# Where the lag kernels of a chunked state-space stage are computed, and when its loads and tables are issued

## The edit

- The lag kernels come out of `leave`: `before` has 80 columns per group instead of 64, the last 16 being `first_in`, the input matrix of one step without a power. `outof` now has the powers 0 to 7 and `into` is one power higher, so that the same product serves both. The 32 separate products are gone; the lags are copied and transposed batch by batch, and `inside` runs one batch behind `leave`.
- The chunks of u of the first 24 groups are fetched at the page of step 8 of the projection into a place of their own, those of the last 8 groups at step 15, as before.
- The tables `outof` of powers 5, 6 and 7 are built at the start of `state_chunks` instead of beside the projection; power 8 falls away; `rate` is made batch by batch in `enter`.
- The last load of `y_rows` is issued in the next block, `head_norm`, and the load of a batch is a function `load_rows`.

```diff
+        outof = arena[:, 4096:8192].rearrange("p (g l c) -> p g l c", g=groups, l=chunk)
...
-        rate = arena[:, 16640:18688].rearrange("p (g n) -> p g n", g=groups)
-        chunks_in = qT[:, 4:8, :].rearrange("p a n -> p (a n)").rearrange("p (g n) -> p g n", g=groups)
+        early_chunks = arena[:, 17152:18688].rearrange("p (g n) -> p g n", g=24)
+        late_chunks = qT[:, 4, :].rearrange("p (g n) -> p g n", g=8)
+        late_powers = 5
         y_rows = qT[:, 4:8, :]
+        first_in = arena[:, 8192:8704].rearrange("p (g c) -> p g c", g=groups)
...
-            yield from turn(in_re, in_im, power_re[:, 0:8, :], power_im[:, 0:8, :], over(fr, 8), over(fi, 8), 8, groups)
+            yield from turn(in_re, in_im, power_re[:, 1:9, :], power_im[:, 1:9, :], over(fr, 8), over(fi, 8), 8, groups)
+            link(nc.vector.tensor_scalar(minus_fi, fi, gcol("sign"), -1.0, ALU.mult, ALU.mult))
...
-            for first, other, by_first, by_other, out, order in (
-                    (raw_b, other_b, in_re, in_im, into, [(7 - j, j) for j in range(8)]),
-                    (raw_c, other_c, power_re, power_im, outof, [(l, l) for l in range(9)])):
-                banked = [bank[7][:, 256 * j:256 * j + 256].rearrange("p (l g) -> p l g", l=8) for j in range(2)]
-                for to, x in zip(banked, (by_first, by_other)):
-                    link(nc.vector.tensor_copy(to, x[:, 0:8, :]))
-                    yield cost(256)
-                for l, at in order:
-                    c, d = (banked if l < 8 else (by_first, by_other))
-                    link(nc.vector.tensor_tensor(a, first, c[:, l, :][:, :, None].broadcast_to([P, groups, 16]),
-                                                 ALU.mult))
-                    yield cost(512)
-                    link(nc.vector.tensor_tensor(b, other, d[:, l, :][:, :, None].broadcast_to([P, groups, 16]),
-                                                 ALU.mult))
-                    yield cost(512)
-                    link(nc.vector.tensor_tensor(out[:, :, at, :], a, b, ALU.add))
-                    yield cost(512)
+            def by_channel(x):
+                return x[:, :, None].broadcast_to([P, groups, 16])
+            def three(first, other, by_first, by_other, out):
+                link(nc.vector.tensor_tensor(a, first, by_channel(by_first), ALU.mult))
+                yield cost(512)
+                link(nc.vector.tensor_tensor(b, other, by_channel(by_other), ALU.mult))
+                yield cost(512)
+                link(nc.vector.tensor_tensor(out, a, b, ALU.add))
+                yield cost(512)
+            banked = [bank[7][:, 256 * j:256 * j + 256].rearrange("p (l g) -> p l g", l=8) for j in range(2)]
+            for to, x in zip(banked, (in_re, in_im)):
+                link(nc.vector.tensor_copy(to, x))
+                yield cost(256)
+            for l in range(8):
+                yield from three(raw_b, other_b, banked[0][:, l, :], banked[1][:, l, :], into[:, :, 7 - l, :])
+            yield from three(raw_b, other_b, fr, minus_fi, first_in)
             link.eng.sem_inc(tables_made.sem, 1)
+            for to, x in zip(banked, (power_re, power_im)):
+                link(nc.vector.tensor_copy(to, x[:, 0:8, :]))
+                yield cost(256)
+            for l in range(late_powers):
+                yield from three(raw_c, other_c, banked[0][:, l, :], banked[1][:, l, :], outof[:, :, l, :])
...
-            link(nc.vector.tensor_copy(rate, mag8[:, :, None].broadcast_to([P, groups, n_chunks])))
-            link(nc.vector.memset(rate[:, :, 0:1], 0.0))
-            yield 3.5
...
+                    if then is not None:
+                        then(sp)
...
+        def load_rows(sp, b):
+            sp.wait_ge(y_kept[b].sem, y_kept[b].at(16))
+            for g in range(8):
+                sp.dma_start(y_rows[16 * g:16 * g + 16, b, :].rearrange("p (i n) -> p i n", i=chunk),
+                             y_dram[:, :, 8 * b + g, :].rearrange("i o n -> o i n")).then_inc(y_in.sem, 16)
...
-            before = arena[:, 0:2048].rearrange("p (g n) -> p g n", g=groups)
-            ends = [arena[:, 8704 + 512 * b:9216 + 512 * b] for b in range(3)] + [hT[:, 6, :]]
+            before = arena[:, 0:2560].rearrange("p (g n) -> p g n", g=groups)
+            ends = [hT[:, 6, :]] + [arena[:, 17152 + 512 * b:17664 + 512 * b] for b in range(3)]
+            rate = hT[:, 7, :].rearrange("p (g n) -> p g n", g=batch)
+            wide = n_chunks + 16
...
-                            load(b - 1)
-                    load(batches - 1)
+                            load_rows(sp, b - 1)
...
+                        if b == 3:
+                            pe.wait_ge(u_late.sem, u_late.at(16 * chunk))
+                        chunks = late_chunks if b == 3 else early_chunks[:, batch * b:batch * b + batch, :]
...
-                            pe.wait_ge(drawn.sem, drawn.at(1))
+                            pe.wait_ge(turned2.sem, turned2.at(2 * batches))
                         else:
                             pe.wait_ge(copied.sem, copied.at(b))
                         for g in range(batch):
-                            last = nc.tensor.matmul(bank[0][:, n_chunks * g:n_chunks * g + n_chunks],
-                                                    outof[:, batch * b + g, 1:9, :].rearrange("p l c -> p (l c)"),
+                            at = wide * (g % 4)
+                            last = nc.tensor.matmul(bank[g // 4][:, at:at + wide],
+                                                    outof[:, batch * b + g].rearrange("p l c -> p (l c)"),
                                                     before[:, batch * b + g, :], start=True, stop=True)
                         last.then_inc(summed.sem, 1)
+                    def turn_lags(c):
+                        pe.wait_ge(drawn.sem, drawn.at(c + 1))
+                        pe.wait_ge(shifted.sem, shifted.at(batches))
+                        nc.tensor.transpose(bank[2 + c][:, 0:P], lags[:, c * P:c * P + P], mat(IDENT)).then_inc(apart.sem, 1)
...
-                    for g in range(groups):
-                        last = nc.tensor.matmul(bank[0][:, 16 * g:16 * g + 16],
-                                                outof[:, g, 0:8, :].rearrange("p l c -> p (l c)"), into[:, g, 7, :],
-                                                start=True, stop=True)
-                    last.then_inc(compared.sem, 1)
                     swap_ends(0)
-                    pe.wait_ge(drawn.sem, drawn.at(1))
-                    for c in range(4):
-                        last = nc.tensor.transpose(bank[1][:, c * P:c * P + P], lags[:, c * P:c * P + P], mat(IDENT))
-                    last.then_inc(apart.sem, 1)
                     swap_ends(1)
                     for b in range(batches):
                         leave(b)
                         if b + 2 < batches:
                             swap_ends(b + 2)
-                        inside(b)
+                        turn_lags(b)
+                        if b >= 1:
+                            inside(b - 1)
+                    inside(batches - 1)
...
-                    act.wait_ge(compared.sem, compared.at(1))
-                    nc.scalar.activation(lags, bank[0][:], ACT.Copy).then_inc(drawn.sem, 1)
                     for b in range(batches):
                         act.wait_ge(scored.sem, scored.at(batches))
                         act.wait_ge(summed.sem, summed.at(b + 1))
-                        nc.scalar.activation(y_chunks[:, b, :], bank[0][:], ACT.Copy).then_inc(copied.sem, 1)
+                        left = [bank[j][:, 0:4 * wide].rearrange("p (g n) -> p g n", g=4) for j in range(2)]
+                        for j in range(2):
+                            last = nc.scalar.activation(
+                                lags[:, P * b + 64 * j:P * b + 64 * j + 64].rearrange("p (g c) -> p g c", g=4),
+                                left[j][:, :, n_chunks:wide], ACT.Copy)
+                        last.then_inc(drawn.sem, 1)
+                        for j in range(2):
+                            last = nc.scalar.activation(by_group(y_chunks[:, b, :])[:, 4 * j:4 * j + 4, :],
+                                                        left[j][:, :, 0:n_chunks], ACT.Copy)
+                        last.then_inc(copied.sem, 1)
...
+                        link(nc.vector.tensor_copy(rate, mag8[:, batch * b:batch * b + batch][:, :, None]
+                                                   .broadcast_to([P, batch, n_chunks])))
+                        link(nc.vector.memset(rate[:, :, 0:1], 0.0))
...
+                        link(nc.vector.tensor_tensor_scan(ends[b], hT[:, 7, :], parts[0], 0.0, ALU.mult, ALU.add))
...
+                        dve.wait_ge(apart.sem, apart.at(c + 1))
                         nc.vector.tensor_tensor(
                             within[c].rearrange("p l (g o) -> p l g o", g=8),
```

(77 more changed lines are left out.)

## What the kernel has to compute

```python
mag = jnp.exp(lr * step)
ar = mag * jnp.cos(li * step)
ai = mag * jnp.sin(li * step)
...
bbr = fr[..., None] * br - fi[..., None] * bi
bbi = fr[..., None] * bi + fi[..., None] * br
bu_r = jnp.einsum('blgc,gpc->blgp', uf, bbr)
bu_i = jnp.einsum('blgc,gpc->blgp', uf, bbi)
...
_, _, xr, xi = lax.associative_scan(_complex_affine_combine, (a_r, a_i, bu_r, bu_i), axis=1)
y = (jnp.einsum('blgp,gcp->blgc', xr, c_re) - jnp.einsum('blgp,gcp->blgc', xi, c_im) + d_skip * uf)
```

## Baseline

| | |
|---|---|
| measured time, median of 3 | 4840.55 us (4834.99 to 4846.76) |
| the profiled execution's own time | 4837.2 us |
| its span | 4835.2 us |
| TensorE matmul busy | 4585.4 us (95%) |
| VectorE busy | 2027.9 us (42%) |
| ScalarE busy | 1463.2 us (30%) |
| GpSimd busy | 1843.1 us (38%) |
| mean granted TensorE clock | 0.97 of full speed |

### Profiler output for the unedited kernel

One profiled execution on the slowest core, in us unless ns is written; L12 is line 12 of the kernel. 1 busy time (PEld: TensorE's weight loads), 2 busy tenths in 40 slices (PEclk: granted clock), 3 DMA queues, 4 the chain that ended last, 5 costly groups with the idle time before them and its releaser, 6 DMA issues. The chain is left out here.

```text
span 4835.2 us, 51463 instructions
## 1 busy us (share of the span) xinstructions
PE 4585.4 (95%) x19930; PEld 3549.5 (73%) x19930; DVE 2027.9 (42%) x4289; ACT 1463.2 (30%) x2188; POOL 1843.1 (38%) x820
## 2 busy tenths in 40 slices
PE   7788899999999999999999989899999998898999
PEld 6547578888888888887887736678878874365887
DVE  8464359933332333333431152444134135644440
ACT  2143323344443111112222234432232232344221
POOL 3014234466665444444443400234444431022443
PEclk9789999999999999999999989999999999999999
DMA  3213124454555555554222200222222221011222
GB/s 137 42 42 109 44 93 137 138 170 163 184 184 188 195 183 190 191 183 141 96 96 97 96 3 27 74 83 96 96 88 96 95 87 48 18 62 58 95 96 83
DMA packets 220706, 520.43 MB, mean 108 GB/s; under 512 B 25648, under 2 KB 91568, under 8 KB 217520
## 3 DMA queue, kind: packets, MB, share of 16 engines
q1 hardware_dynamic: 135984, 450.03, 28.3%
q10 hardware_dynamic: 84480, 67.12, 4.2%
HBM read 445.77 MB, written 71.30 MB: 107 GB/s over the span
## 5 line engine op out<-in xcount | busy, mean ns | idle before, releaser
L196 POOL TENSOR_TENSOR ring_rounded<-ring,highs_rounded 128x1024 fp32r<-128x1024 f32 x687 | 1682.8, 2451 | 2841.9 <-ACT highs_rounded L190 2841.9
L442 PE MATMUL bank<-arena_rounded,ring_rounded 128*128 128x512 f32 (+1 forms) x4488 | 1779.6, 397 | 84.4 <-DVE hT_rounded L460 41.6
L444 PE MATMUL bank<-arena_rounded,highs_rounded 128*128 128x512 f32 (+1 forms) x4488 | 1758.9, 392 | 0.0
L190 ACT ACTIVATE highs_rounded<-ring 128x1024 fp32r<-128x1024 f32 x687 | 728.0, 1061 | 2039.7 <-PE bank L444 1597.5
L443 PE MATMUL bank<-hT_rounded,highs_rounded 128*128 128x512 f32 x3128 | 1221.5, 391 | 0.0
L442 PEld LDWEIGHTS bank<-arena_rounded,ring_rounded 128*128 128x128 f32 x4488 | 855.0, 190 | 270.9 <-issue 82.0
L444 PEld LDWEIGHTS bank<-arena_rounded,highs_rounded 128*128 128x128 f32 x4488 | 852.2, 190 | 193.6
L443 PE MATMUL bank<-arena_rounded,highs_rounded 128*128 128x512 f32 (+1 forms) x2112 | 825.0, 391 | 0.0
L443 PEld LDWEIGHTS bank<-hT_rounded,highs_rounded 128*128 128x128 f32 x3128 | 592.0, 189 | 124.8 <-issue 0.2
L443 PEld LDWEIGHTS bank<-arena_rounded,highs_rounded 128*128 128x128 f32 x2112 | 403.5, 191 | 86.4
L1327 DVE TENSOR_TENSOR arena<-qT,arena 128x512 f32<-128x512 f32 x64 | 150.4, 2350 | 363.1 <-ACT qT L1292 362.6
(11 more groups left out here) (336 smaller groups left out, 4312.3 us busy)
## 6 DMA issues: line engine op xcount, KB each, us to landing
ring<-pages_in SPq DMA_DIRECT2D x687, 512.0 KB, 3.3
act_table<-arena SPq DMA_DIRECT2D x128, 256.0 KB, 3.9
gate_table<-qT SPq DMA_DIRECT2D x16, 2048.0 KB, 7.2
arena<-act_table ACTq DMA_DIRECT2D x128, 256.0 KB, 3.9
arena<-gate_table ACTq DMA_DIRECT2D x32, 1024.0 KB, 8.4
arena<-mem_in SPq DMA_DIRECT2D x3, 1024.0 KB, 4.9
arena<-spread_in SPq DMA_DIRECT2D x5, 512.0 KB, 4.7
xT<-x_in SPq DMA_DIRECT2D x8, 256.0 KB, 6.1
```

The lines of the kernel that those rows point to most:

```text
L190: nc.scalar.activation(f32r(page_high(p)), slot(p), ACT.Copy).then_inc(masked_pages.sem, 1)
L196: nc.gpsimd.tensor_tensor(f32r(slot(p)), slot(p), part_of(page_high(p)), ALU.subtract).then_inc(split_pages.sem, 1)
L442: low_last = nc.tensor.matmul(out, f32r(w_low), f32r(x_high), start=start, stop=False)
L444: return low_last, nc.tensor.matmul(out, f32r(w_high), f32r(x_high), start=False, stop=stop)
```

## On the chip

The kernel needs nearly the same time, 0.3% less.

| | before | after |
|---|---|---|
| measured time, median of 8 | 4840.14 us (4831.16 to 4846.76) | 4826.3 us (4817.68 to 4828.85) |
| the profiled execution's own time | 4837.2 us | 4828.85 us |
| its span | 4835.2 us | 4826.7 us |
| TensorE matmul busy | 4585.4 us | 4582.5 us |
| mean granted TensorE clock | 0.970 | 0.971 |

The ratio is 0.997, with a 95% interval from 0.9960 to 0.9981: the kernel became 9 to 19 us faster. The profiled execution of after is the longest of its eight, so its span shows less than the medians.

What follows compares the result with a forecast made beforehand. Most of the kernel was taken as bound by TensorE, but the changed stretch (122 to 203 us) by engines waiting in a chain; 16 - 4 + 4, about 16 us off 4840.55, gave 4824.5 us, range 4817 to 4834.

Steps and rivals of the forecast that it cites:

- The start of the stage: End of the projection: fetching only a quarter of u there ends the block about 3.5 us earlier; tables leave VectorE too.
- The entries: State stage: VectorE enters at about 134 to 136 us instead of 144; four batches bring the last scan to about 152.
- VectorE's nine table operations: Start of the state stage, before VectorE enters: some 6.5 us if each takes 0.7 us.
- the transposes and copies ahead of the first entry: Start of the state stage: with u there, the first product waits only for these, about 2.7 us.
- 4.2 us per batch: State stage: four batches of some 4.2 us each bring the last scan to about 152 us.
- The lag products: Before leave: 11.70 us of products, which held VectorE idle for 8.00 us, are gone; leaving starts about 16 us earlier.
- What leave gives back: In leave: the lags' copies, transposes and wider products per batch give back 3 to 4 us, as TensorE waits for them.
- The end of the stage: After the last sum: the last row loads no longer hold the block, which returns 4 us.
- The strongest way to a slower kernel: State stage: nine table operations take 2.7 us each, four lag transposes stall TensorE 2 us more each; about 4851 us.

## Review

### Why the forecast time was right, and what of its sum was not

The forecast was 4824.5 us and 16 us saved; measured were 4826.3 us and 13.8 us (9 to 19), and in the profiled executions the state-space stage ended 10.0 us earlier. The time and its direction came out; one term of the sum was too large, and one had the wrong reason. That the total came within 2 us is in part luck: the forecast put all of its 16 us into this stage, where the traces show 10.0, and at the end of the same two executions 8.5 us were left. The rest of the 13.8 us between the medians, no trace of the two kernels shows.

**The main cause of the gain** is that the chain of waits in this one stage became shorter at both its ends and in its middle, with no part that carries it alone. From the traces: the stage starts 4.21 us earlier, of which 2.28 us are lost again up to the last scan; VectorE waits 0.58 us instead of 8.00 us between the last scan and leave, of which 3.65 us are given back in leave; and from the last sum to the next block it is 0.25 us instead of 4.56 us. That is 1.9 + 3.8 + 4.3 = 10.0 us. The clock doesn't explain it: over the stage it was 0.78 of full speed on average before and 0.76 in the changed kernel. Undoing single parts of the change gave 4828.7 us (lag products separate again), 4829.0 us (last row load inside again), 4821.6 us (no early fetch) and 4824.2 us (late tables back beside the projection), all at least 11 us below the 4840 us of the kernel before; the second and the last of these are one time each. The next block then started 2.1 us later, 0.1 us earlier, 3.5 to 4.8 us earlier (two profiles) and 1.1 us earlier than in the changed kernel. So these runs support the stretches of the trace, but they don't share the 10.0 us out among the parts, as the return of the clock moved from run to run as well.

**The start of the stage** (forecast 3.5 us earlier, as the queue has a quarter of the data to fetch at the end): 4.21 us. The issue of the eight fetches took 3.74 us instead of 7.28. The page "Perfetto Trace Analysis" of the Trainium skill, section "What 'DMA-bound' means", says that a solid stretch of transfers on the issuing engine's track is the making of descriptors and not the moving of data; this trace is in keeping with that, but doesn't test it: a quarter of the data in as many transfers took half the issue time. With the tables put back beside the projection the stage started 1.4 us later, so VectorE would have been the next to hold it.

**The entries** (forecast: VectorE enters at 134 to 136 us, four batches of 4.2 us, last scan at 152): this is the step that failed. VectorE's nine table operations took 0.69 us each, as forecast, and it entered at 136.68, 0.7 us behind the forecast, but the last scan ended at 158.90, 6.9 us behind it. The batches began 8.43, 6.02 and 4.26 us apart, since TensorE's products with u for the first two batches (the entries) took 6.93 us each instead of 3.68. It ran them at half clock: 0.50 from about 124.4 to 148.2 us, after 4.1 us of idling ahead of the stage. Even the transposes and copies ahead of the first entry, forecast at 2.7 us, took 3.81 (2.85 where the clock was up). The forecast's 4.2 us per batch lies between the 4.40 and 3.66 us that the kernel before needed where its clock was up, and is what the batches take at full clock (4.26 us); no term of the sum stood for the half clock. With three extra products that kept TensorE busy up to the end of the projection and changed nothing else, the clock stayed at 1.00 through the entries, these took 3.68 us, the last scan ended at 149.13, and the kernel took 4814.2 us, 12 us less than the changed kernel's 4826.3. The page "TensorE: Matmul & The Clock Gate" of the Trainium skill, section "HAM oscillation — how this bites in real kernels", says that a wait of TensorE for data can drop its clock, so that the work behind it starts cold, and advises to keep it busy; this run agrees, with its 12 us. Seven such products in the kernel before gave nothing (ratio 1.0006, 0.9996 to 1.0015): there the clock fell again soon after each of two later gaps, of 2.02 and 1.47 us.

**The lag products** (forecast: gone, so that leaving starts 16 us earlier): they are gone, and their wait of 8.00 us with them, but leaving started 9.35 us earlier, because of the entries. Part of that wait was the half clock too: the products' 11.70 us in the kernel before ran at 0.50 from about 159.3 us on. With the separate products put back alone, 5.74 us of wait came back and the next block started 2.1 us later, 0.5 us of which came from a later start of the stage.

**What leave gives back** (forecast 3 to 4 us): 3.65 us. TensorE now waits for ScalarE's copies ahead of a batch's lag transpose (0.49 us in each of the last two batches), and its first leave came at half clock, 3.70 us against 1.96 for a later one. How the 3.65 us divide between the two is not shown.

**The end of the stage** (forecast: 4 us back, because the last row load moved out): the size was right, 4.31 us, the reason only half. In the new order two products with u, 8.11 us of TensorE, follow the last leave, and they cover the queue's work: with the last load back inside, the queue ended at 192.32 us and the last sum at 192.93, and the next block started at 193.18, no later. In the old order the move alone cut this gap from 4.56 to 0.69 us. Either part of the change, the new order of the products or the moved load, does it, and both together pay once.

**The strongest way to a slower kernel** (tables at 2.7 us each, and stalls of 2 us more per lag transpose) didn't come: the tables took 0.69 us. An operation of 2.70 us stands once in the trace of the kernel before, from 87.61 to 90.31 us, beside an operation of GpSimd from 87.05 to 89.76 us; in this stage GpSimd is idle. And each lag transpose cost a wait of 0.49 us at most, not 2.

**What stays open.** What sets the moment at which the clock returns wasn't found. In the kernel before with only the last row load moved, the last scan ended 5.06 us later than in the kernel before itself, with the same work up to there. TensorE also idled for 5.92 us ahead of leave in the changed kernel, and its clock fell there to 0.50 from about 158.5 to 168.7 us; no run filled that wait. So the parts of the change have prices only by their stretches, and whether the kernel without the early fetch (4821.6 us) is faster than with it (4826.3 us) isn't settled.

### What to carry to other kernels

In a stage of short products and waits, price TensorE's work at both clock levels, by rows at either, before adding up what an earlier start brings: here an early fetch worth 4 to 5 us with the entries at full clock brought nothing that the times show, and three idle-time products of 0.9 us each brought 12 us. Where a block ends with a meeting of engines, look at which one is last, and don't add up two parts of a change that both take the same one off the end. When one stage is all that changed, follow its stretches and the start of the next block; with times that spread by 10 us they say more than a single time.

### What the runs showed of the hardware

- TensorE stayed at half clock while it was busy almost without a gap: in the changed kernel from 125.8 to about 148.2 us, through products of 64 columns and transposes. With all of u fetched at the end of the projection, and so a start 4 us later, it was back at full clock 3.6 and 4.6 us into the stage, in two profiles of two.
- The clock also fell while TensorE was busy: in the kernel before, during the products of 16 columns, from 1.00 to 0.50, with TensorE and its weight loads busy all through these windows:

```profile
154.00:158.00 4.00, 4.00 (x38) 4.00 (x38) 3.64 (x5) 0.00 (x0) 0.00 (x0) 1.00 0.00 0
158.00:162.00 4.00, 4.00 (x27) 4.00 (x26) 2.62 (x4) 0.00 (x0) 0.00 (x0) 0.66 0.01 4
162.00:166.00 4.00, 4.00 (x20) 4.00 (x21) 0.00 (x0) 0.00 (x0) 0.00 (x0) 0.50 0.00 0
```

- Products of 64 columns, each with its own weight load, took nearly twice as long at half clock: 32 instructions took 6.93 us at 0.50 and 3.68 us at 1.00, which is 217 and 115 ns each. The weight loads slowed with them, from 192 ns at full clock to 334 ns on average in the two entries at half clock, where they overlap, back to back in both.
